# A hybrid decoder step on one core: token columns 264 apart again, an fp32 pass for the gate columns, later side work in the mixer, and the key store on GpSimd

## The chip, the cores and the metric

The kernel runs on one core of one Trainium2 chip. The metric is the device time of one execution in microseconds. Before the change it was 1625.5 us, the median of 3 runs from 1624.05 to 1628.57. One of the executions was also profiled; it took 1624.23 us, of which 1622.3 us lie between its first and its last instruction (the span).

## The reference

One layer of a hybrid decoder is computed for 264 tokens: 256 of a prompt and 8 samples with a cached past of 2048 positions each. D is 2048.

```
proj  = x @ w_in                      # 7184 columns: DeltaNet q,k,v,z; 16 gate columns (beta, decay); MoBA q,k,v
beta  = sigmoid(proj[ba]);  g = -exp(a_log) * softplus(proj[aa] + dt_bias)
group A: conv(4) + silu, l2norm, gated delta rule in chunks (8 heads x 128), rmsnorm * silu(z)
group B: each query takes the 3 best past key blocks of 256 by q . mean(k), softmax over them and its own block
x = LN(ALPHA*x + concat(A, B) @ w_out)
x = LN(ALPHA*x + cross_attention(x, memory 256 tokens) @ w_o)      # 4 heads
x = LN(ALPHA*x + (silu(x@w1a) * (x@w1b)) @ w2)                     # hidden 5632
```

The layer's keys and values, the conv edge and the DeltaNet states are outputs too. Everything is fp32.

## The kernel before, in words

**Products in two parts.** Activations lie with the features on the 128 partitions, as 16 chunks of 264 tokens (KC = 16, T = 264). Every activation and weight is split into a rounded part and a rest (`xh`, `xl`; `wh`, `wl`), both in a format that TensorE takes in one pass. A *unit* is one 128x2048 slice of weights against all tokens: for each chunk k it issues `wh*xh`, `wh*xl`, `wl*xh`, that is 48 matmuls into one PSUM bank (`products`, `unit`, lines 519 to 537). The stages are: 8 units of queries ("q"), 48 mixer units (32 "a", of which each fourth is a MoBA key head, then 16 "b": 8 MoBA values, 8 z gates), 16 of the output projection ("out"), 4+4+4+4 around cross attention, then the FFN in three rounds (w1a 32, w2a 16, w1b 32, w2b 16, w1c 24, w2c 16).

**The weight pipeline.** SyncE loads 1 MB of raw weights into one of two slots once the slot is free (`load_unit`), ScalarE rounds it into `wh` (`upper`, line 505), VectorE subtracts (`lower`, line 510), TensorE multiplies. Each engine takes its work in program order; everything else is written by hand between these steps.

**Layout of the activations.** `xh` and `xl` are allocated with 266 columns a chunk; all stages but w1a read 264 of them. In w1a the first LayerNorm scale and bias columns of the second norm are carried as columns 264 and 265 (`RH`, `RL`): chunks 0 to 3 come from `rx`, the other 12 from the wide `xh`, `xl`. The FFN's inner activations `gh`, `gl` are allocated with 264 columns a chunk.

**The opening.** Query unit 0 works on weights and tokens that arrive in four parts. Then unit 1, then the 16 gate columns as 48 matmuls of 16 weight columns (`abh`, `abl`), unit 2, three transposes of the result, unit 3 and so on. SyncE loads K pages of the samples (512 KB each, a ring of 8) behind the weights of units 2 and 3; pages 6 and 7 wait for the gate columns (`wait(sp, s_pe, "ab")`), as their room is that of `abh` and `abl`.

**Work beside the mixer units.** `beside(u, k)` is called behind chunk k of mixer unit u, `behind(u)` behind the unit. Units 0 to 31 carry the K page scores (line 2099: 32 query columns against 128 positions, four pages in the four column quarters of the array) and the delta rule (`delta`). From unit 32 (KEY_UNITS) on: the samples' block choice (`pick_blocks`, `gather_blocks`, `largest`, `probabilities` on VectorE), prompt attention for one head a unit (`head_turn` and `head_values` at k = 1 and 5, `value_turn`, `head_scores`), and 16 groups of page values (`groups_at`, `page_values`). A group takes 24 V pages of 64 KB; SyncE issues 12 and GpSimd the other 12 (`load_values`, line 604), in a ring of three groups. Units 43 and 44 end with the sample states (`state_rows`), unit 46 has the sum for the samples' RMS norm.

**The hand-over to "out".** SyncE's order at the end is: V pages of group 15, weights 44, states of samples 0 to 3, a wait for the last `dn_prompt` store, states 4 to 7, weights 45, 46, the rows `u_scratch`, weights 47, a wait for the key store, the residual `xf` (2 MB), weights 48 (the first of w_out) and 49. ScalarE issues the stores of keys and values, edge and conv state in unit 42. Behind unit 47 ScalarE rounds the mixed heads into `xh` (chunks 8 to 15 from `qb`, then 0 to 7 from `pj`), VectorE makes `xl`, and the first "out" unit takes chunks 8 to 15 and then 0 to 7.

The functions that the change touches:

## Time and profile before

| | |
|---|---|
| median of 3 runs | 1625.5 us |
| the profiled execution | 1624.23 us, span 1622.3 us |
| TensorE matmuls busy | 1555.7 us, 96% of the span |
| TensorE weight loads busy | 1508.0 us, 93% |
| VectorE, ScalarE, GpSimd busy | 932.6, 645.5, 189.6 us |
| granted TensorE clock, mean | 0.993 |
| moved by DMA | 365.2 MB, 225 GB/s over the span |

A matmul's duration in this profile (about 0.28 us) is longer than the distance between two starts, as matmuls are pipelined. So the pace of a stage is read from the distance of starts: first and last start of one line in a window, divided by the number of intervals. A line issues one of the three matmuls of a chunk, so one interval of a line is three matmuls, and 16 intervals are a unit. "PEclk" is the granted TensorE clock: 1.00 is 2.4 GHz, 0.5 is 1.2 GHz. In a timeline row, the bracket holds the idle time before the instruction and what ended it.

### The profile page before, as it was taken

The numbers are of one execution on the slowest core, as the hardware profiler recorded it, in microseconds if no ns is written. First come the engines' busy times: TensorE is split into PE (matmuls) and PEld (weight loads), VectorE is DVE, ScalarE is ACT, GpSimd is POOL, SyncE is SP. The second block draws the span as 40 slices with busy tenths as digits, with TensorE's granted clock in tenths as the row PEclk, the third lists the DMA queues.
The fourth block names the chain that finished last, engine by engine and source line by source line (L and its number), as shares of the span: only waits on it lengthen the run. The fifth ranks groups of instructions, "written<-read, shape, count | busy, mean of one in ns | idle before, by whom it ended". The sixth has DMA issues, their size and how long they took to land.

```text
span 1622.3 us, 36189 instructions
## 1 busy us (share of the span) xinstructions
PE 1555.7 (96%) x14693; PEld 1508.0 (93%) x14693; DVE 932.6 (57%) x1121; ACT 645.5 (40%) x753; POOL 189.6 (12%) x290
## 2 busy tenths in 40 slices
PE   7999999999989878999999999999999999999996
PEld 6999999999878778998899999999999999999996
DVE  3445656557744346675487666666666644444566
ACT  3434343342513534454454333444333333333344
POOL 0000202011598501000100000000011000000000
PEclk9999999999999999999999999999999999999998
DMA  8488879776788977554755554555776655554453
GB/s 328 168 328 316 333 255 368 265 302 230 209 249 253 311 253 299 181 169 170 256 185 182 176 178 167 182 181 193 244 259 239 211 197 181 177 177 170 164 183 116
DMA packets 104418, 365.16 MB, mean 225 GB/s; under 512 B 14369, under 2 KB 48490, under 8 KB 77290
## 3 DMA queue, kind: packets, MB, share of 16 engines
q1 hardware_dynamic: 89682, 322.66, 57.0%
q0 software_dynamic: 12528, 37.24, 6.8%
q10 hardware_dynamic: 2096, 3.70, 0.7%
q8 instruction: 79, 1.29, 0.3%
q14 instruction: 33, 0.27, 0.0%
HBM read 353.27 MB, written 10.47 MB: 224 GB/s over the span
## 4 chain that ended last, share of the span: by engine, by line
PE 76%; issue 8%; DVE 4%; ACT 4%; DMA 3%; POOL 2%; SPq 2%; POOLq 1%; ACTq 0%; DVEq 0%
PE psum_g L525 21%; PE psum_g L526 21%; PE psum_g L527 21%; PE M L2099 3%; PE M L2114 3%; DVE wl L510 2%; ACT wh L505 2%; DMA raw<-w_in_t 1%; PE M L525 1%; PE M L526 1%; PE M L527 1%; PE psum_g L2404 1%; DMA raw<-w_out_t 1%; POOL pj L604 1%; SPq L672 1%
## 5 line engine op out<-in xcount | busy, mean ns | idle before, releaser
L525 PE MATMUL psum_g<-xh,wh 128*128 128x264 f32 (+1 forms) x2440 | 718.4, 294 | 27.7 <-DVE wl L510 13.3
L526 PE MATMUL psum_g<-xl,wh 128*128 128x264 f32 (+1 forms) x2440 | 700.9, 287 | 0.0
L527 PE MATMUL psum_g<-xh,wl 128*128 128x264 f32 (+1 forms) x2440 | 697.5, 286 | 0.0
L510 DVE TENSOR_TENSOR wl<-raw,wh 128x2048 fp32r<-128x2048 f32 (+1 forms) x223 | 504.6, 2263 | 319.8 <-ACT wh L505 319.0
L505 ACT CAST wh<-raw 128x2048 fp32r<-128x2048 f32 (+1 forms) x223 | 418.3, 1876 | 268.5 <-PE psum_g L527 206.2
L525 PEld LDWEIGHTS psum_g<-xh,wh 128*128 128x128 f32 x2440 | 463.5, 190 | 43.1 <-issue 26.0
L526 PEld LDWEIGHTS psum_g<-xl,wh 128*128 128x128 f32 x2440 | 464.4, 190 | 3.4 <-issue 3.2
L527 PEld LDWEIGHTS psum_g<-xh,wl 128*128 128x128 f32 x2440 | 463.1, 190 | 0.0
L525 PE MATMUL psum_g<-gh,wh 128*128 128x264 f32 x704 | 200.3, 285 | 0.2 <-DVE wl L510 0.2
L527 PE MATMUL psum_g<-gh,wl 128*128 128x264 f32 x704 | 199.4, 283 | 0.0
L526 PE MATMUL psum_g<-gl,wh 128*128 128x264 f32 x704 | 199.4, 283 | 0.0
L525 PEld LDWEIGHTS psum_g<-gh,wh 128*128 128x128 f32 x704 | 132.5, 188 | 0.6 <-DVE wl L510 0.4
L526 PEld LDWEIGHTS psum_g<-gl,wh 128*128 128x128 f32 x704 | 132.7, 188 | 0.0
L527 PEld LDWEIGHTS psum_g<-gh,wl 128*128 128x128 f32 x704 | 132.0, 187 | 0.0
L2099 PE MATMUL M<-kring,pj 128*32 128x128 f32 x1536 | 61.9, 274 | 1.6 <-DMA sraw<-cache_k_t 1.6
L2114 PE MATMUL M<-chain 128*128 128x128 f32 x448 | 60.6, 276 | 0.7 <-POOL chain L782 0.7
L2099 PEld LDWEIGHTS M<-kring,pj 128*32 128x32 f32 x1536 | 53.9, 110 | 7.3 <-issue 5.0
L845 POOL DMA_DIRECT2D out_dn_sample<-state x8 | 7.2, 904 | 447.7 <-DVE state L2010 447.7
L2114 PEld LDWEIGHTS M<-chain 128*128 128x128 f32 x448 | 55.2, 191 | 2.3 <-issue 1.1
L1265 ACT ACTIVATE sg<-psum_g 128x264 f32<-128x264 f32 x28 | 11.0, 393 | 113.8 <-PE psum_g L527 113.8
L604 POOL DMA_DIRECT2D pj<-cache_v x102 | 54.9, 539 | 10.9 <-issue 6.7
L782 POOL TENSOR_TENSOR chain<-chain,C 128x512 f32<-128x512 f32 x28 | 42.1, 1505 | 112.6 <-PE M L2114 70.5
(430 smaller groups left out, 1652.9 us busy)
## 6 DMA issues: line engine op xcount, KB each, us to landing
raw<-w_t SPq DMA_DIRECT2D x88, 1024.0 KB, 4.8
raw<-w_in_t SPq DMA_DIRECT2D x55, 1024.0 KB, 7.2
kring<-cache_k_t SPq DMA_DIRECT2D x96, 512.0 KB, 5.3
sraw<-cache_k_t SPq DMA_DIRECT2D x32, 512.0 KB, 6.5
raw<-w_out_t SPq DMA_DIRECT2D x16, 1024.0 KB, 5.0
raw<-w2a_t SPq DMA_DIRECT2D x16, 1024.0 KB, 4.8
raw<-w2b_t SPq DMA_DIRECT2D x16, 1024.0 KB, 4.8
raw<-w2c_t SPq DMA_DIRECT2D x16, 768.0 KB, 4.2
```

The source lines that it names most:

```text
L505: nc.scalar.copy(wh[:, u % 2, 0:nk], raw[:, u % 2, 0:nk]).then_inc(hi_done, 1)
L510: eng.tensor_tensor(wl[:, u % 2, 0:nk], raw[:, u % 2, 0:nk], wh[:, u % 2, 0:nk].bitcast(F32), ALU.subtract).then_inc(raw_used, 1)
L525: nc.tensor.matmul(out, hi_w, x_hi(k), start=(k == order[0]), stop=False)
L526: nc.tensor.matmul(out, hi_w, x_lo(k), start=False, stop=False)
L527: last = nc.tensor.matmul(out, lo_w, x_hi(k), start=False, stop=(k == order[-1]))
L604: eng.dma_start(v_pages[s][:, t], a["cache_v"][0, ds(pages[6 * n_ + t], 1), :, h].rearrange("a t d -> t (a d)"))\
L672: sp.dma_start(state_half(b, s), a["state_dn"][0, b, 4 * s:4 * s + 4].rearrange("h d e -> d h e"))\
L782: nc.gpsimd.tensor_tensor(cm, at0, over(mask), ALU.mult).then_inc(b_pool.sem, 1)
L1265: nc.scalar.activation(sg[:], psum_g[:, 0, 0:T], ACT.Silu).then_inc(psum_free, 1)
L2099: last = nc.tensor.matmul(M[rows:rows + 32, pg // 4, (pg % 4) * P:(pg % 4 + 1) * P], qz[:, b + 4 * (p % 2), h], k_slot(m)[:, h * P:(h + 1) ...
L2114: last = nc.tensor.matmul(out(w), lhs(w), rhs(w), start=True, stop=True)
L2404: last = nc.tensor.matmul(psum_g[:, t], m[:, 4 * u + k, t * P:(t + 1) * P], w_at(w, k), start=(u == 0 and k == 0 and w is wh and m is mem_ ...
```

## The change

1. `xh` and `xl` are [128, 16, 264] again. The two extra columns of w1a get their own layout: chunks 0 to 4 in `rx`, chunks 5 to 15 in the tail of `xh` and `xl`, all 272 columns (1088 bytes) apart.
2. The gate columns are computed behind query unit 0, from the unsplit fp32 tokens and weights, as 16 matmuls of 32 weight columns, four at a time in the four column quarters (16 of the 32 columns are wanted in each); three fp32 matmuls with a selection matrix sum the quarters and transpose. The split `abh`, `abl` and its ScalarE and VectorE steps go, with SyncE's wait for "ab". K pages 0 to 7 are loaded two at a time behind the weights of units 3 to 6.
3. Page value groups come half a unit later (group 0 behind unit 35, group 15 within unit 43). `head_turn` goes from k = 1 to 3, `head_values` from 5 to 6, the probabilities' transposes from 5 to 9. On VectorE, `gather_blocks(6, 8)`, `largest` and the `spread`s come behind `lower`. GpSimd's `level(3, 0)` and `level(3, 1)` come one V group earlier.
4. SyncE loads weights 35, 38 and 45 one step earlier. The stores of keys and values, edge and conv state are issued by GpSimd, behind the last V group.
5. The RMS sum goes from unit 46 to unit 47, behind its third chunk. Unit 47 takes chunks 8 to 15 first, so ScalarE rounds the new chunks 8 to 15 into `xh` during unit 47; their rests come on VectorE before `gated(7)`.

```diff
-        xh_wide = sb("xh", [P, KC, T + 2], F32R)
-        xl_wide = sb("xl", [P, KC, T + 2], F32R)
-        xh, xl = xh_wide[:, :, 0:T], xl_wide[:, :, 0:T]
+        xh = sb("xh", [P, KC, T], F32R)
+        xl = sb("xl", [P, KC, T], F32R)
-        rx = sb("rx", [P, 2, 4, T + 2], F32R, sF)
+        rx = sb("rx", [P, 2, 5, T + 8], F32R, sF)
-            group = 2 * (u - KEY_UNITS - 3) + end
+            group = 2 * (u - KEY_UNITS - 3) + end - 1
-        RH = lambda k: rx[:, 0, k] if k < 4 else xh_wide[:, k]
+        WIDE, FIRST_WIDE = T + 8, 5
+        wide_h, wide_l = (x[:].rearrange("p k n -> p (k n)")[:, KC * T - (KC - FIRST_WIDE) * WIDE:KC * T]
+                          .rearrange("p (k n) -> p k n", n=WIDE) for x in (xh, xl))
+        RH = lambda k: rx[:, 0, k, 0:T + 2] if k < FIRST_WIDE else wide_h[:, k - FIRST_WIDE, 0:T + 2]
...
 # SyncE
-                    if m == K_RING - 2:
-                        wait(sp, s_pe, "ab")
-                if u in (2, 3):
-                    load_pages(u - 2)
+                if 3 <= u < 7:
+                    half = u - 3
+                    load_pages(half // 2, range(2 * (half % 2), 2 * (half % 2) + 2))
...
             load_states(0, 4)
+            ahead(45)
             sp.wait_ge(s_out, 64)
             sp.wait_ge(v_used, 14)
             load_states(4, 7)
             sp.wait_ge(v_used, 15)
             load_states(7, 8)
-            ahead(45)
             ahead(46)
 # GpSimd, behind the last V group and the memset of zk
+            pool.wait_ge(v_used, 15)
+            pool.wait_ge(psum_free, 4 * turn + FIRST_Z + 2)
+            wait(pool, a_pool, "edge", STAGES["a"][1] - 1)
+            for name, tile in (("kv", kv), ("edge", edge)):
+                pool.dma_start(o[name], tile[:]).then_inc(e_out, 16)
+            pool.dma_start(o["conv_kept"], a["state_conv"][0, :, 1:3]).then_inc(conv_kept, 16)
 # ScalarE, unit 47 (before: behind its last chunk)
+                    wait(act, w_dve, "out")
+                    for g in range(2):
+                        wait(act, f_pe, f"read{2 + g}")
+                        nc.scalar.copy(xh[:, 8 + 4 * g:12 + 4 * g], qb[:, 4 * g:4 * g + 4]).then_inc(f_act.sem, 1)
 # VectorE, at the start of w1a
+            dve.wait_ge(mem_out, 32)
             first_sum(xf, fsum[:])
 # TensorE
+            def ab_products(i):
+                for g in range(4):
+                    k = 4 * i + g
+                    c = k - (g == 3)
+                    last = nc.tensor.matmul(M[32 * g:32 * g + 32, 0, 0:T], ab_columns[:, 16 * c:16 * c + 32], x_in[:, k],
+                                            start=(i == 0), stop=(i == 3), skip_group_check=True)
+            products(pe, psum_g[:, 0, 0:T], 0, lambda w, s, k: w[:, s, k], XH, XL, KC, before=quarter, done=mm_done)
+            pe.wait_ge(d_ab, 16)
+            for i in range(4):
+                last = ab_products(i)
+            last.then_inc(s_pe.sem, 1)
             unit(pe, turn, 1, XH, XL)
-            products(pe, M[0:16, 0, 0:T], 0, lambda w, s, k: (abh if w is wh else abl)[:, k], XH, XL,
-                     KC).then_inc(s_pe.sem, 1)
+            nc.tensor.matmul(M[:, 1, 0:16], abt[:, 0:P], absel, start=True, stop=True)
+            nc.tensor.matmul(M[:, 1, 16:32], abt[:, P:2 * P], absel, start=True, stop=True)
+            nc.tensor.matmul(M[0:8, 1, 32:48], abt[:, SEQ:T], absel, start=True, stop=True).then_inc(s_pe.sem, 1)
...
+                if u == UNITS - 1:
+                    unit(pe, turn, u, XH, XL, after=lambda k: beside(u, k), order=mixed, read=f_pe.sem, read_at=(11, 15))
```

## Rows read from the trace of the kernel before

**Rows 1.** The page, part 1: engine, busy us, share, instructions.
```profile
PE 1555.7 (96%) x14693; PEld 1508.0 (93%) x14693; DVE 932.6 (57%) x1121; ACT 645.5 (40%) x753; POOL 189.6 (12%) x290
```

**Rows 2.** Line 527 in windows 1110:1280, 1290:1380, 900:1000: count, durations (ns), first to last start.
```profile
L527 PE MATMUL psum_g<-xh,wl x457: 280/284/292, 1112.0 to 1280.0; 128*128 128x264 f32 x153
L527 PE MATMUL psum_g<-gh,wl x220: 281/283/288, 1300.6 to 1380.0; 128*128 128x264 f32 x110
L527 PE MATMUL psum_g<-xh,wl x203: 282/287/290, 899.8 to 999.8; 128*128 128x266 f32 x102
L527 PE MATMUL psum_g<-rx,wl x68: 282/286/286, 900.2 to 996.1; 128*128 128x266 f32 x68
```

**Rows 3.** Timeline of the opening, TensorE, ScalarE, VectorE, SyncE: start, us, engine, line.
```profile
20.15 0.39 PE L525 MATMUL psum_g<-xh,wh 128*128 128x264 f32 x1 [2.28 <-DVE wl L510]
22.91 1.90 ACT L505 CAST wh<-raw 128x2048 fp32r<-128x2048 f32 x1 [4.55 <-DMA raw<-w_in_t]
33.62 0.37 ACT L882 COPY kv<-M 16x264 f32<-16x264 f32 x1 [5.39 <-PE M L527]
39.50 0.39 ACT L873 ACTIVATE qb<-psum_g 128x264 f32<-128x264 f32 x1 [3.70 <-PE psum_g L527]
24.84 2.29 DVE L510 TENSOR_TENSOR wl<-raw,wh 128x2048 fp32r<-128x2048 f32 x1 [4.41 <-ACT wh L505]
34.66 16.03 SPq L500 DMA_DIRECT2D raw<-w_in_t  x4
```

**Rows 4.** The chain that ended last, first page score burst: start, us, what.
```profile
79.63 1.89 PE M L2099 x64
```

**Rows 5.** Stretches: us, busy (count) of PE, PEld, DVE, ACT, POOL, then PEclk, DMA, GB/s.
```profile
20.20:27.90 7.70, 7.70 (x51) 7.62 (x52) 2.52 (x2) 1.96 (x2) 0.00 (x0) 0.78 0.96 367
426.20:439.00 12.80, 12.55 (x84) 11.05 (x85) 6.77 (x13) 3.06 (x9) 10.08 (x20) 0.87 0.89 269
596.00:607.10 11.10, 8.60 (x56) 8.38 (x56) 5.29 (x6) 5.66 (x8) 0.00 (x0) 0.85 0.69 264
```

**Rows 6.** Waits of TensorE, 400 to 660 us: total us, times, longest.
```profile
PE psum_g L525 <- DVE wl L510: 7.7, 5, 3.0
PE M L2212 <- DVE kring L1560: 5.5, 5, 1.9
PE M L2217 <- ACT kring L1014: 4.9, 4, 2.5
PE M L2309 <- ACT sconv L1073: 3.4, 1, 3.4
```

**Rows 7.** Line 604, GpSimd's V page loads: count, durations (ns), first to last start.
```profile
L604 POOL DMA_DIRECT2D pj<-cache_v x102: 535/537/607, 421.4 to 552.7; - x102
```

**Rows 8.** Timeline of the hand-over, SyncE, ScalarE, TensorE.
```profile
569.03 0.18 ACT L934 ACTIVATE C<-psum_g 128x8 f32<-128x8 f32 x1 [2.77 <-PE psum_g L527]
571.96 1.30 SPq L500 DMA_DIRECT2D raw<-w_in_t  x2
578.79 1.90 ACT L505 CAST wh<-raw 128x2048 fp32r<-128x2048 f32 x1 [9.30 <-DMA raw<-w_in_t]
588.65 0.36 SPq L500 DMA_DIRECT2D raw<-w_in_t  x1
589.12 0.36 SPq L712 DMA_DIRECT2D xf<-x_t  x1
589.53 8.73 SPq L500 DMA_DIRECT2D raw<-w_out_t  x2
610.26 0.36 PE L525 MATMUL psum_g<-xh,wh 128*128 128x264 f32 x1 [3.17 <-DVE xl L1699]
```

**Rows 9.** DMA issues: queue, count, KB each, us to landing.
```profile
out_kv<-kv ACTq DMA_DIRECT2D x1, 2112.0 KB, 8.5
mem_in<-mem_t POOLq DMA_DIRECT2D x1, 2048.0 KB, 8.5
out_dn_prompt<-chain POOLq DMA_DIRECT2D x4, 128.0 KB, 6.2
```

More of the change, by code:

```diff
@@ L517, in lower_next, with products @@
             lower(dve, turn, u + 1, nk) if u < 3 else lower(dve, turn + 1, 0, nk)
-        def products(pe, out, s, w_at, x_hi, x_lo, nk, before=lambda k: None, after=lambda k: None, done=None, order=()):
+        def products(pe, out, s, w_at, x_hi, x_lo, nk, before=lambda k: None, after=lambda k: None, done=None, order=(),
+                     read=None, read_at=()):
             order = tuple(order) or tuple(range(nk))
@@ L529, in products, with unit @@
                     last.then_inc(done, 1)
+                if k in read_at:
+                    last.then_inc(read, 1)
                 after(k)
             return last
-        def unit(pe, turn, u, x_hi, x_lo, width=T, nk=KC, before=lambda k: None, after=lambda k: None, order=()):
+        def unit(pe, turn, u, x_hi, x_lo, width=T, nk=KC, before=lambda k: None, after=lambda k: None, order=(),
+                 read=None, read_at=()):
             pe.wait_ge(raw_used, turn * 4 + (u + 3))
@@ L536, in unit @@
             products(pe, psum_g[:, u % 2, 0:width], u % 2, lambda w, s, k: w[:, s, k],
-                     x_hi, x_lo, nk, before, after, mm_done, order)
+                     x_hi, x_lo, nk, before, after, mm_done, order, read, read_at)
         def unit_done(eng, turn, u):
@@ L807, in _ @@
             values(2, (3,))
-            level(3, 0)
-            for group in range(3, 9):
+            level(3, 1)
+            values(3)
+            for group in range(4, 9):
                 values(group)
@@ L1645, in _ @@
                     score_rows()
-                if u + 1 <= UNITS:
-                    lower(dve, turn, u + 1)
+                lower(dve, turn, u + 1)
+                if u == KEY_UNITS + 3:
+                    spread(0)
+                    nc.vector.tensor_copy(pown.rearrange("p b h -> p (b h)"), M[:, 0, 384:448]).then_inc(e_dve.sem, 1)
+                elif 0 < u - KEY_UNITS - 3 < NSAMP:
+                    spread(u - KEY_UNITS - 3)
                 step(2)
@@ L1663, in _ @@
                     gather_blocks(3, 6)
+                elif u == KEY_UNITS + 2:
+                    gather_blocks(6, BLOCKS)
+                    largest()
                 elif u == KEY_UNITS + 5:
@@ L2257, in beside @@
                     delta(p, 4 * r + k // 4)
+                if k == 3 and 0 <= j - 1 < H:
+                    head_turn(j - 1)
+                elif k == 6 and 0 <= j - 1 < H:
+                    head_values(j - 1)
                 if k == 1:
-                    if 0 <= j - 1 < H:
-                        head_turn(j - 1)
                     if u == KEY_UNITS + 1:
@@ L2271, in beside @@
                 elif k == 5:
-                    if 0 <= j - 1 < H:
-                        head_values(j - 1)
-                    if u == KEY_UNITS + 3:
-                        wait(pe, e_dve, "norm")
-                        for t in range(6):
-                            last = nc.tensor.transpose(M[:, 0, t * 64:(t + 1) * 64], probs[:, t * P:(t + 1) * P], ident[0:64, 0:64])
-                        last.then_inc(e_pe.sem, 1)
-                        wait(pe, e_dve, "diag")
-                        nc.tensor.matmul(M[:, 0, 384:448], const("ones", 64), own_diag, start=True, stop=True).then_inc(e_pe.sem, 1)
                     if u == UNITS - 4:
@@ L2290, in beside @@
                 elif k == 9:
+                    if u == KEY_UNITS + 3:
+                        wait(pe, e_dve, "norm")
+                        for t in range(6):
+                            last = nc.tensor.transpose(M[:, 0, t * 64:(t + 1) * 64], probs[:, t * P:(t + 1) * P], ident[0:64, 0:64])
+                        last.then_inc(e_pe.sem, 1)
+                        wait(pe, e_dve, "diag")
+                        nc.tensor.matmul(M[:, 0, 384:448], const("ones", 64), own_diag, start=True, stop=True).then_inc(e_pe.sem, 1)
                     if 0 <= j < H:
@@ L2324, in _ @@
                     norms(i)
-                unit(pe, turn, u, XH, XL, after=lambda k: beside(u, k))
+                if u == UNITS - 1:
+                    unit(pe, turn, u, XH, XL, after=lambda k: beside(u, k), order=mixed, read=f_pe.sem, read_at=(11, 15))
+                else:
+                    unit(pe, turn, u, XH, XL, after=lambda k: beside(u, k))
                 behind(u)
```

96 lines of the change are left out of this document (38 added, 58 removed).

## The prediction

> **What bounds the kernel now.** I read four views in this order. The page's first part first: TensorE's matmuls are busy 96% of the span and its weight loads 93% [rows 1], so a gain has to be a faster pace of TensorE or one of its few pauses. Second, the pace of one line in long windows [rows 2]. In w1b, w1c the third matmul of a chunk starts 457 times in 168.0 us: 368.4 ns a chunk, 5.895 us a unit. In w2b, same weight tiles, same 264 columns, but tokens from `gh`: 220 times in 79.4 us, 362.6 ns a chunk, 5.80 us a unit. In w1a (266 columns) 203 + 68 = 271 records in 100.0 us: 370.4 ns, 5.93 us a unit. Third, the waits of TensorE, which lie in the opening and between 400 and 660 us: 21.5 us in the four groups shown [rows 6] and a few smaller ones. Fourth, the timeline of the two places that the change rearranges: the opening [rows 3], and V pages and hand-over to "out" [rows 7, 8].
>
> **Columns 264 apart.** The two paces of 264-column units differ by 0.095 us (2.0 ns a matmul), with nothing waiting in either window. What differs is the tile that streams: `xh`, `xl` have chunks 1064 bytes apart, `gh`, `gl` 1056 bytes. So the starts of `gh` chunks all are multiples of 32 bytes from the first, those of `xh` only of 8. I take it that this is the cause, and that `xh` at 1056 gets the pace of `gh`. Lower bound of the gain 0 (the cause is another one, such as where the tiles lie), upper 0.095 us a unit. I take the upper, as these are the nearest rows. Where nothing but TensorE sets the pace: 56 units of w1b, w1c: 5.3 us. w1a goes to 1088 bytes apart, still 266 columns: the same 2 ns on 48 x 32 matmuls, 3.0 us (bounds 0 and 4.2, the pace of `gh` with no price for two columns). Of the 32 "a" units I count 23 (2.2 us): the first nine are paced by the K pages too, of which TensorE once waited for one, so what they gain comes back as a longer wait. "out", xq, xo are 24 units, of which some wait for weights behind the memory loads: 1.6 us. Queries and "b" are inside the terms below. Sum 12.1 us.
>
> The Trainium skill speaks against this term: "TensorE: Matmul & The Clock Gate", section "Back-to-back issue gap", makes the distance of matmuls a function of the number of columns alone, N/2.4 ns and 2.5 ns more, without regard to where they lie. By it 264 columns cost 112.5 ns wherever they come from and this term is 0. The rows show 122.8 and 120.9 ns for the same N, so this case's trace departs from it; the rule is kept below as a rival.
>
> **The opening.** Before: unit 0 ends at 17.87, TensorE idles 2.28 us for the weights of unit 1, and starts at 20.15 [rows 3]. The clock is then granted at 0.78 on average over the 7.7 us of unit 1, where it is 1.00 in the stretches without a pause [rows 5]; that is the lower level (1.2 GHz) for some 3.4 us and costs 1.7 us. Unit 1 ends at 27.9, the gate columns at 33.6, unit 2 at 39.5.
> After: 16 fp32 matmuls in four column quarters. A score burst is built alike, 32 fp32 matmuls of 128 columns in quarters, 1.89 us [rows 4]; with 264 columns and half as many, 1.89 x 264/128 / 2 = 1.95 us. They fit into the pause of 2.28 us, so they cost nothing; if they ran one after the other (7.8 us) they would cost 5.5 us. Unit 1 starts at 20.2 and, if the filled pause keeps the clock up, ends at 26.0. Three small matmuls, an estimated 0.45 us as for the three transposes they replace. Unit 2 then needs its own weights: raw landed at 22.9, rounding 1.90 us to 24.8, the rest 2.29 us to 27.1 [rows 3]. So it runs 27.2 to 33.0 instead of 33.7 to 39.5: 6.5 us, and the clock decides only 0.6 of these. Everything behind follows: ScalarE's chain of gate functions starts from unit 2's end as before. The load of unit 4's weights, held until 34.66 by the wait for "ab" [rows 3], goes out at 27; K pages in pairs spread 4 MB over four units. I add 0.3 us for the five later query units at the new pace: 6.8 us (bounds 1 and 8).
>
> **Units 32 to 43.** Between units 34 and 35 TensorE waits 3.0 us for weights [rows 6], because VectorE does `gather_blocks` and `largest` ahead of `lower`. After, `lower` follows ScalarE at once: 0.8 us is left. But `largest` is then 6 us later, the exponentials behind it too, and ScalarE's next rounding stands behind these; the transposes of the probabilities, even at k = 9, wait some 1.4 us for them. The clock dip behind the pause (0.87 over 12.8 us [rows 5]) should go. Net 1.9 us. `head_turn` waits 5.5 us and `head_values` 4.9 us in all [rows 6]; two chunks (0.74 us, and a delta step of about 0.9 before it) later the first mostly vanishes, but where ScalarE is late the second keeps its time, one chunk later: together 4 to 8 us. V groups half a unit later take away the last wait for a page and waits around `spread` (2 us more).
> This would be over 10 us, but GpSimd caps it. Its V page loads (192, of which the row has the first and the last) run without pause from 421.4 to 552.7 [rows 7], and none of them is removed or made faster; it starts as much earlier as the work before it, 8.9 us (6.8 + 2.2), no more. In the time base of before (everything ahead taken out), the last page lands at 554.2. Its group, 24 fp32 matmuls against a burst's 32 in 1.89 us [rows 4], ends at 555.6; 8 chunks and the rest of unit 43 follow to 559.4, where it was 569.0 [rows 8].
>
> **The hand-over,** in the same time base. State rows 1.9, unit 44 6.2: 567.5. Its second row burst waits for the states of samples 4 to 7. These still start behind the last `dn_prompt` store, which GpSimd issues behind its last V load and which takes 6.2 us [rows 7, 9], at 560, but into queues that are no longer full of the key store: landed at 568.5, rows to 570.4. Weights 45, 571.96 before, because they stood behind the states [rows 8], are there; ScalarE's wait of 9.3 us for them goes. Unit 45: its turn at k = 9 waits for rows that VectorE copies only behind the next `lower` (weights 46 land at 572): to 577.2, 3.1 us; end 579.4. Unit 46 to 585.3. Weights 47 go out at 578.7 (588.65 before [rows 8]), ready 587.3: unit 47 to 593.6, with no wait for the RMS sum (3.4 before [rows 6]). Weights 48 stand behind the 2 MB of `xf` and land at 592.5, then ScalarE has: rounding 1.9, Ln and Exp with two table loads 3.2, two copies 2.1, and VectorE's rest 1.2. So "out" starts at 599.9 and waits 1.2 us more for chunks 0 to 7. Before, 610.26 [rows 8]: 9.2 us earlier. The pause of 6 us will bring the clock down as other pauses of over 2 us did (0.85 in the stretch before "out" [rows 5]): 1.7 us back. Gain from unit 32 to "out": 7.5 us (bounds 1 and 12; units 32 to 47 at the new pace are in it).
>
> **Free.** The key store on GpSimd's queue: ScalarE saves 1 us in unit 42; the wait for it on SyncE is only reached near 579, 24 us behind its issue. A 2 MB transfer from the same queue took 8.5 us, as did the store from ScalarE's [rows 9]. The wait for `mem_out` in w1a: those stores were issued stages before. If the cover goes, each costs what it is late, one to one.
>
> **Sum.** 12.1 + 6.8 + 7.5 = 26.4 us off 1624.2 of the profiled execution (span 1622.3 and 1.9 around it): 1597.8. The median of the runs stood 1.3 above that execution: 1599.
>
> **Rivals.**
> A, the spacing does nothing: a matmul's time goes by its columns, and the two paces have another cause, such as the place of the tiles. Then 12.1 are missing, and 0.3 in the opening: 1611.5. (The rule of the Trainium skill above says so.) For: the streams differ in place as well as in spacing. Against: 2 ns in every window [rows 2]. 10%.
> B, the hand-over is bound by bytes and ends where it did: states, keys, four weights and `xf` are moved in the same 50 us in another order, and weights 46 land no earlier. Then 1 of 7.5 is left: 1605.5. For: ScalarE waited 9.3 us for weights with the queues full [rows 8]. 20%.
> C, all goes well there: GpSimd's cap does not bite and the clock stays up: 12 us instead of 7.5: 1594.5. 16%.
> D, slower. The key store in GpSimd's software queue crawls. SyncE waits for it ahead of `xf` and weights 48. It has 24 us of cover over its start; from there each us is on the path. To lose all of 26 us it must take over 50 us against 8.5 [rows 9]: say 60 gives 1636. 3%.
> E, the opening gives only 1 to 3 us, as the quarters do not overlap on 264 columns: 1604. 6%.
> My forecast holds the other 45%.
>
> About 0.3% (5 us) is what a measurement of this kernel can tell from no change. Range 1591 to 1609: from C's better side, through B and E, short of A. Faster 0.95, same 0.02, slower 0.03.
>
> **What would show it.** w1b units at 5.80 and w1a at 5.84 us; first start of unit 1 near 20.2, of unit 2 near 27.2, with the gate matmuls 1.95 us long; unit 35 within 1 us of 34's end; GpSimd's loads still without pause for 131 us; "out" starting some 18 us (8.9 + 7.5 and the clock) before 610. Wrong if w1b stays at 5.89 (A), if weights 46 are what unit 46 waits for (B), or if SyncE sits at the key store (D).

## The result, and the profile after

The changed kernel takes 1617.91 us (median of 5 runs, 1610.99 to 1619.90) against 1628.57 before (5 runs beside it, 1624.05 to 1629.70): a ratio of 0.9932, interval 0.9905 to 0.9959. It is faster, by 11 us where 26 were forecast, and lies outside the range of 1591 to 1609. The profiled execution took 1618.02 us, span 1616.0; before 1624.23 and 1622.3. So the two profiled executions differ by 6.2 us only, and what is read from the traces below adds up to that, not to 11.

The page's first part: TensorE is busy for the same share as before [rows 1], and for 11 us less in sum.

```profile
PE 1544.8 (96%) x14680; PEld 1498.1 (93%) x14680; DVE 932.9 (58%) x1123; ACT 644.8 (40%) x752; POOL 192.2 (12%) x293
```

Line 521 (527 before [rows 2]) in the same three windows; minimum, median and maximum duration in ns, first to last start:

```profile
L521 PE MATMUL psum_g<-xh,wl x468: 281/283/286, 1110.5 to 1279.8; 128*128 128x264 f32 x156
L521 PE MATMUL psum_g<-gh,wl x232: 281/283/286, 1296.1 to 1379.8; 128*128 128x264 f32 x116
L521 PE MATMUL psum_g<-xh,wl x187: 281/287/292, 900.0 to 999.0; 128*128 128x266 f32 x187
L521 PE MATMUL psum_g<-rx,wl x82: 283/284/289, 904.1 to 999.7; 128*128 128x266 f32 x82
```

In w1b and w1c 169.3 us over 467 chunks is 362.5 ns, 5.80 us a unit (5.895 before). In w1a 269 records in 99.7 us is 372.0 ns, 5.95 us a unit, where 5.84 was forecast and 5.93 was before.

The opening, timeline of TensorE (the first three rows and the last) and of ScalarE (start, us, engine, line), against [rows 3]:

```profile
17.40 1.99 PE L2069 MATMUL M<-pj,kv 128*32 128x264 f32 x32
20.05 0.39 PE L519 MATMUL psum_g<-xh,wh 128*128 128x264 f32 x1 [0.66 <-DVE wl L503]
27.16 0.39 PE L519 MATMUL psum_g<-xh,wh 128*128 128x264 f32 x1 [0.55 <-DVE wl L503]
...
33.69 1.28 ACT L890 ACT_TABLE_LOAD   x1
35.22 1.28 ACT L892 ACT_TABLE_LOAD   x1
37.00 1.89 ACT L498 CAST wh<-raw 128x2048 fp32r<-128x2048 f32 x1
...
41.27 0.39 PE L519 MATMUL psum_g<-xh,wh 128*128 128x264 f32 x1 [2.23 <-DVE wl L503]
```

The gate products take 1.99 us inside the old pause, and units 1 and 2 start at 20.05 and 27.16: as forecast. But ScalarE then does two table loads for the gate functions, 1.28 us each, ahead of rounding the weights of unit 4, which had landed at 34.0, and TensorE stands still for 2.2 us at 39.0.

The waits of TensorE from 400 to 660 us (total, times, longest), against [rows 6]:

```profile
PE M L2264 <- DMA chain<-state_dn: 8.0, 1, 8.0
PE M L2133 <- POOL chain L781: 6.7, 1, 6.7
PE psum_g L519 <- DVE wl L503: 5.6, 4, 2.1
PE psum_g L519 <- ACTq L942: 3.4, 1, 3.4
PE M L2231 <- DVE kring L1564: 2.9, 5, 1.2
PE M L2250 <- DMA pj<-cache_v: 2.6, 2, 1.5
```

The waits that the change aimed at are smaller or gone; two new ones head the list. Their places in the timeline, with the row that answers to [rows 7] first (GpSimd's V loads, first to last start) and then those for [rows 8]:

```profile
L604 POOL DMA_DIRECT2D pj<-cache_v x102: 537/537/607, 416.5 to 547.9; - x102
```
```profile
450.49 7.04 POOL L604 DMA_DIRECT2D kring<-cache_v  x12 [0.69 <-issue]
457.55 1.27 POOL L781 TENSOR_TENSOR chain<-chain,C 128x512 f32<-128x512 f32 x1
458.87 1.44 PE L2133 MATMUL M<-chain 128*128 128x128 f32 x5 [6.72 <-POOL chain L781]
...
548.33 13.09 SPq L671 DMA_DIRECT2D chain<-state_dn  x8
549.99 0.57 POOL L822 DMA_DIRECT2D out_kv<-kv  x1
565.70 3.27 PE L2264 MATMUL M<-chain,kring 128*16 128x128 f32 x64 [8.05 <-DMA chain<-state_dn]
568.39 1.90 ACT L498 CAST wh<-raw 128x2048 fp32r<-128x2048 f32 x1 [10.25 <-DMA raw<-w_in_t]
```

GpSimd's stream of V loads is 131.4 us long as before (131.3) and starts 4.9 us earlier, as the work ahead of it does. A mask that TensorE's triangular solve needs (part of the delta rule, line 781) stands behind twelve V loads in GpSimd's queue, and TensorE waits 6.7 us for it. States 0 to 3, issued at 548.3 where before it was 548.4, are waited for until 565.7. A transfer reports its landing in 16 parts; none of the parts of these eight transfers lands between 554.7 and 559.3. By the DMA packets that start in that time, GpSimd's queue moves 1.73 MB, the key store above all, and SyncE's queue 0.11 MB.

The lead is lost on SyncE's queue too. Its V page loads (first to last start) before, in the kernel after, and in e9 below, which has the new opening with the old order of the mixer:

```profile
L604 SPq DMA_DIRECT2D pj<-cache_v x72: 332/333/1752, 412.8 to 547.5; - x72
L604 SPq DMA_DIRECT2D pj<-cache_v x72: 332/333/1461, 407.9 to 547.9; - x72
L602 SPq DMA_DIRECT2D pj<-cache_v x72: 332/333/1434, 405.6 to 540.6; - x72
```

These loads stand ahead of the states. In the kernel after they start 4.9 us earlier and end 0.4 us later; with the old order of the mixer they move with the lead (7 us).

The new pauses have the lower clock level behind them. Four stretches of the kernel after (us, busy time and count of PE, PEld, DVE, ACT, POOL, then granted clock, DMA share, GB/s), against [rows 5]:

```profile
38.90:46.20 7.30, 5.07 (x30) 4.93 (x29) 5.07 (x6) 2.29 (x2) 0.00 (x0) 0.77 0.81 299
452.00:463.00 11.00, 4.28 (x46) 3.55 (x48) 1.85 (x4) 0.00 (x0) 10.39 (x19) 0.69 0.91 268
557.50:568.50 11.00, 2.95 (x58) 2.24 (x60) 0.00 (x0) 0.56 (x3) 0.00 (x0) 0.69 1.01 319
603.00:610.00 7.00, 3.59 (x18) 3.62 (x19) 4.40 (x8) 5.27 (x7) 0.00 (x0) 0.76 0.47 153
```

Between its first 20 us and its last 16, the clock was granted at 1.2 in place of 2.4 GHz for 31 us of this execution, and for 14 us before. Half of the difference, 8.5 us, is an upper bound of the work lost, as TensorE also stood waiting in some of these stretches.

### The profile page after: what moved, and what is told of

Same layout as the page of the kernel before. It is cut to its first block, busy times and chain, and to the rows that moved or that the text cites. A ratio compares the mean times of both kernels' runs of the same rounds, so it can differ in the third digit from the quotient of the medians.

```text
span 1616.0 us, 36184 instructions
## 1 busy us (share of the span) xinstructions
PE 1544.8 (96%) x14680; PEld 1498.1 (93%) x14680; DVE 932.9 (58%) x1123; ACT 644.8 (40%) x752; POOL 192.2 (12%) x293
## 4 chain that ended last, share of the span: by engine, by line
PE 74%; SPq 6%; DVE 5%; issue 5%; ACT 4%; DMA 4%; POOL 1%; POOLq 0%; ACTq 0%; DVEq 0%
PE psum_g L519 21%; PE psum_g L520 20%; PE psum_g L521 20%; PE M L2118 3%; SPq L604 3%; PE M L2133 3%; DVE wl L503 2%; ACT wh L498 2%; SPq L671 1%; DMA raw<-w_out_t 1%; PE psum_g L2427 1%; DMA raw<-w_in_t 1%; PE M L519 1%; PE M L520 1%; PE M L521 1%
## 5 line engine op out<-in xcount | busy, mean ns | idle before, releaser
L519 PE MATMUL psum_g<-xh,wh 128*128 128x264 f32 (+1 forms) x2414 | 708.9, 294 | 25.4 <-DVE wl L503 10.9
L520 PE MATMUL psum_g<-xl,wh 128*128 128x264 f32 (+1 forms) x2414 | 688.6, 285 | 0.0
L521 PE MATMUL psum_g<-xh,wl 128*128 128x264 f32 (+1 forms) x2414 | 688.0, 285 | 0.0
L519 PEld LDWEIGHTS psum_g<-xh,wh 128*128 128x128 f32 x2414 | 458.5, 190 | 41.5 <-issue 25.8
L520 PEld LDWEIGHTS psum_g<-xl,wh 128*128 128x128 f32 x2414 | 458.9, 190 | 3.1 <-issue 2.9
L521 PEld LDWEIGHTS psum_g<-xh,wl 128*128 128x128 f32 x2414 | 456.8, 189 | 0.0
```

What stands on the lines that cost most here:

```text
L519: nc.tensor.matmul(out, hi_w, x_hi(k), start=(k == order[0]), stop=False)
L520: nc.tensor.matmul(out, hi_w, x_lo(k), start=False, stop=False)
L521: last = nc.tensor.matmul(out, lo_w, x_hi(k), start=False, stop=(k == order[-1]))
```

## Experiments

The expectations count units through: n 0 to 7 are the queries, n 8 to 55 the mixer's (unit 43 of the prediction is n 51), n 56 the first of "out"; their "out starts, 623.4" is the end of n 57. The columns are the ends of units in the profiled execution of each kernel, in us, then the time from the end of n 42 to that of n 57, the median of the timed executions and its ratio to before (e6 and e8 ran once):

```
                     n 4    n 17    n 42    n 50    n 52    n 57   42 to 57   median   ratio (interval)
before              53.6   151.9   423.2   558.2   578.5   623.5    200.3
after               49.0   148.3   418.4   544.9   575.5   623.4    205.0    1617.9   0.9932 (0.9905-0.9959)
e1_layout           55.0   154.1   425.1   560.9   581.3   627.6    202.6    1618.8   0.9944 (0.9926-0.9962)
e9_opening          47.0   145.5   416.7   552.4   574.0   620.3    203.7    1616.3   0.9929 (0.9907-0.9951)
e18_open_gates      44.7   142.1   412.2   549.0   570.7   614.9    202.7    1612.8   0.9919 (0.9900-0.9938)
e2_wide280          48.7   145.8   415.9   542.5   573.6   617.8    201.9    1616.3   0.9938 (0.9921-0.9955)
e3_levels           48.8   149.8   420.1   553.5   578.9   626.3    206.3    1615.9   0.9925 (0.9907-0.9944)
e4_order            48.7   146.5   416.9   582.8   602.0   647.2    230.3    1641.1   1.0085 (1.0068-1.0102)
e6_quarter_states   47.3   143.8   414.8   541.3   567.8   610.9    196.1    1607.4
e8_half_v           47.3   146.9   417.1   551.4   584.1   629.1    212.0    1624.1
e7_gates            44.8   142.9   414.7   541.5   571.8   617.9    203.2    1613.3   0.9915 (0.9898-0.9931)
e10_fill            48.7   145.5   415.5   540.1   571.7   616.8    201.3    1616.3   0.9941 (0.9924-0.9957)
e11_split           47.3   145.0   415.1   550.0   580.4   625.0    209.9    1623.5   0.9988 (0.9975-1.0001)
e13_split12         48.9   146.5   416.8   546.7   575.6   622.2    205.4    1619.3   0.9953 (0.9935-0.9972)
e14_store_late      48.7   147.5   417.6   544.2   567.9   620.3    202.7    1616.8   0.9945 (0.9923-0.9967)
e15_gates_store     44.7   143.9   414.4   540.9   563.8   617.3    202.9    1611.4   0.9914 (0.9893-0.9934)
e16_all             44.6   142.3   412.6   542.1   568.5   621.3    208.7    1617.7   0.9951 (0.9934-0.9968)
e17_keys_early      44.7   142.0   412.1   538.8   565.5   612.6    200.5    1609.9   0.9903 (0.9883-0.9923)
```

**The layout alone, and w1a 1120 bytes apart.** e1 is the kernel before with `xh`, `xl` contiguous, `rx` and the wide chunks as in the change. e2 is the kernel after with

```diff
-        WIDE, FIRST_WIDE = T + 8, 5
+        WIDE, FIRST_WIDE = T + 16, 5
```

> The kernel before with the layout alone: xh, xl contiguous (chunks 1056 B apart), the raw tokens of w1a 1088 B apart, nothing else of the change. Theory S (the matmul distance goes by where the moving chunks lie): units of w1b, w1c 5.80 us (5.89 before), of w1a 5.95 (5.93), out/xo 5.81; from w1a to the end some 4.5 us less, in all 6 to 9 us below the kernel before (ratio 0.9945 to 0.996), with the waits between 400 and 620 us as they were. Rival R1 (another part of the change made the pace): w1b stays at 5.89 and the time at 1.000.

> The kernel after with the raw tokens of w1a 280 columns (1120 B) apart instead of 272 (1088 B), still 266 columns read. Theory S64 (chunks whose starts are all multiples of 64 B, as at 1088 B, cost more than such at 1056 or 1120 B, where every second start is an odd multiple of 32 B): units of w1a go from 5.95 to 5.84 us, 3.5 us off the time (ratio to after 0.998, to before 0.991). Rival R2 (266 columns cost 124 ns a matmul wherever they lie): w1a stays at 5.95 and the time is that of after.

In e1 a unit of w1b and w1c takes 5.80 us and one of w1a 5.95: the layout makes the pace, and gives 0.56% of the change's 0.68%. In e2 w1a stays at 5.95, so the 1088 bytes are not at fault.

**The disputed cost by itself.** e5 and e12 add series of 135 matmuls behind the last sum, 45 triples (high, low, high) as in a unit, each series with a source line of its own.

> The kernel after, with sixteen series of 135 products (high, low and high again, as in a unit) behind its last sum, each on a line of its own in the source, so the time is some 260 us longer. Columns read, bytes from chunk to chunk, first byte: 264 at 1056, 1064, 1072, 1088, 1120, at 1056 from byte 8 and from byte 32; 266 at 1064, 1088, 1120, and at 1088 from byte 32; 256 at 1056 and 1024; 264 and 256 at one place; 264 at 1056 once more. Theory L (starts that are multiples of 32 B are cheap, 8 B ones cost 2 ns, and a 266-column row costs 3 ns over a 264-column one at any distance): 264 gives 120.9 ns at 1056, 1072?, 1088, 1120 and from byte 32, 122.8 at 1064 and from byte 8; 266 gives 124 at each. Rival N (columns alone count): all of 264 within 0.5 ns of each other, 266 0.8 ns more, 256 3.3 ns less.

> The kernel after with fourteen other series of 135 products behind its last sum. Theory K (the distance of two matmuls goes by the pieces of 32 B that the moving row touches, 33 of them 120.7 ns, 34 of them 124.1, 32 of them 118.0): 264 columns at 1056 B 120.7; 258 and 260 from byte 0 (33 pieces) 120.7; 260 from byte 16 (still 33) 120.7; 260 from byte 24 (34) 124.1; 262 from byte 16 (34) 124.1; 256 from byte 16 (33) 120.7; 264 from byte 16 (34) 124.1; 272 at 1120 B (34) 124.1 and from byte 16 (35) 127.5; 248 (31) 115.3 to 118; 240 (30) 112 to 118; 266 at 1120 B 124.1; 264 again 120.7. Rival C (columns count one by one, and a start off 32 B costs 3 ns): 258 from 0 118.8, 260 from 16 122 or more, 260 from 24 the same as from 16, 272 at 1120 B 124.1.

First starts of six series of e5 (264 columns with chunks 1064 and 1072 bytes apart; at 1056 from byte 8 and from byte 32; then 266 columns at 1064 and at 1088):

```profile
1615.39 0.29 PE L2543 MATMUL M<-xh,wh 128*128 128x264 f32 x1
1631.94 0.28 PE L2544 MATMUL M<-xh,wh 128*128 128x264 f32 x1
...
1681.18 0.29 PE L2547 MATMUL M<-xh,wh 128*128 128x264 f32 x1
1697.93 0.28 PE L2548 MATMUL M<-xh,wh 128*128 128x264 f32 x1
1714.25 0.28 PE L2549 MATMUL M<-xh,wh 128*128 128x266 f32 x1
1731.02 0.29 PE L2550 MATMUL M<-xh,wh 128*128 128x266 f32 x1
```

The difference of two starts over 135 is the distance of two matmuls: (1631.94 - 1615.39) / 135 = 122.6 ns. The first series of each probe, 264 at 1056, holds one distance of 315 ns at its start and comes to 122.0 with it, 120.6 without; the table has the same series run again at the end. All of them:

```
e5   264 at 1056  120.6   at 1064  122.6   at 1072  121.5   at 1088  121.4   at 1120  121.7
     264 at 1056, from byte 8  124.1   from byte 32  120.8   always the same chunk  120.0
     266 at 1064  124.2   at 1088  124.2   at 1120  124.1   at 1088 from byte 32  123.7
     256 at 1056  118.0   at 1024  119.9   always the same chunk  119.9
e12  at 1056: 240  112.2   248  115.2   258  120.3   260  120.0   264  120.7
     at 1056 from byte 16: 256  118.5   260  119.1   262  121.3   264  121.4   260 from byte 24  121.8
     at 1120: 266  124.1   272  125.4   272 from byte 16  124.8
```

So the same 264 columns cost 120.0 to 124.1 ns by their addresses, and rival N falls. 266 columns cost 124 at every distance tried, 3.5 more than 264 at 1056 and 1.3 less than 272. Theory L is right for 264 at 1064 and for 266 columns, but a start 8 bytes off costs 124.1 and not 122.8, and 1072 and 1088 cost 0.8 to 0.9 more than 1056. The counting of 32-byte pieces (theory K) falls: 264 from byte 16 touch 34 pieces and cost 121.4, not 124.1. Rival C falls as well: 258 columns cost 120.3, not 118.8. Which rule holds stays open. The Trainium skill, "TensorE: Matmul & The Clock Gate", section "Back-to-back issue gap", gives N/2.4 + 2.5 ns for a matmul without the cost of its weight load, without regard to addresses; an estimate by it is 102.5 to 115.8 ns for 240 to 272 columns. No run here agrees with it: those took 112.2 to 125.4.

**GpSimd's masks ahead, SyncE's old order.** e3 puts the masks of the last pair ahead of the V loads that they stood behind (`level(3, 2)` in front of `values(4)`, and so on). e4 has SyncE's weights one V group later, as before the change (part of its edit):

```diff
-            ahead(38)
             for group in range(3, 15, 2):
                 values(group)
                 values(group + 1)
-                ahead(39 + (group - 3) // 2)
+                ahead(38 + (group - 3) // 2)
             values(15)
+            ahead(44)
```

> The kernel after with GpSimd's masks of levels 2 to 6 of the last pair ahead of the V loads that they stood behind (level 2 ahead of group 4). Both theories: the pause of 7.0 us at 452 goes (under 1 us left), and unit 45 (24.8 us) falls to 15 to 17. Theory M (masks in GpSimd's queue are a cost of their own): out starts 6 to 9 us earlier than after's 623, time 1610. Theory Y (V pages and states are bound by their bytes, so that any lead is given back at the states): TensorE's wait for states 0 to 3 grows from 8 to 13 us or more, and out starts within 2 us of after's.

> The kernel after with SyncE's weight loads one V group later again, as in the kernel before (ahead(38) behind groups 3 and 4, ..., ahead(44) behind group 15), ahead(45) still in front of states 4 to 7. Theory O (the early ahead() makes SyncE stand at a weight slot while V pages wait): V group 15 and states 0 to 3 are issued 3 us or more earlier than 548.3, the waits for V pages (1.4 and 1.8) go, that for the states falls from 8.0 to under 5; time 1612 to 1614. Theory Y (bytes): states 0 to 3 land within 1.5 us of 565.7, the time is after's within 2 us.

In e3 the stall of 6.7 us goes (1.2 us are left), and TensorE waits 15.3 us for V pages: GpSimd's stream is 139.6 us long, since it now stands at masks (3.4 us at 464 once). n 50 ends 8.6 us later than in the kernel after, n 57 2.9 us later, and the median is that of the kernel after within the intervals: theory Y as far as the time goes. e4 is the opposite of theory O. TensorE's page groups, half a unit later, now stand behind weights that stand behind the next pages. The waits of SyncE from 400 to 600 us, then of ScalarE from 470 to 600:

```profile
SPq L604 <- PE M L2250: 33.1, 7, 7.2
```
```profile
ACT wh L498 <- DMA raw<-w_in_t: 30.6, 5, 7.0
```

The new order of SyncE is no cost but a must: without it the changed kernel is 23 us slower.

**Bytes or issues.** e6 loads one head of four of each half state; e8 the first 64 of 128 tokens of each V page.

> The kernel after, but of the eight samples' states only one head of four of each half is loaded (1 MB in place of 4 MB, the same 16 issues); the rest of the slots holds what lay there. Theory Y (the hand-over is bound by bytes): the wait of 8.0 us for states 0 to 3 falls to under 3, weights 46 and 47 land earlier, out starts 7 us or more before 623.4. Rival I (bound by the order of issues and their waits): states still land within 3 us of 565.7, and out starts within 3 us of after's.

> The kernel after, but of each V page only the first 64 of 128 tokens are loaded (32 KB in place of 64 KB; 384 issues as before). Theory Y: the stretch from unit 43 to 52 was bound by bytes: GpSimd's loads take less than 110 us (131.9), units 45 to 52 fall by 10 us or more together, and out starts 12 us or more earlier. Rival Q (GpSimd's and SyncE's issues and what stands between them bind it): its loads still take about 130 us, and out starts within 4 us of after's.

In e8 DMA share and rate fall, and GpSimd's stream of loads does not get shorter. A window of the kernel after, the same of e8, and e8's loads:

```profile
480.00:500.00 20.00, 19.66 (x250) 18.37 (x243) 12.62 (x18) 4.31 (x9) 17.60 (x30) 1.00 0.88 248
```
```profile
480.00:500.00 20.00, 19.84 (x234) 18.72 (x234) 11.77 (x17) 4.30 (x9) 18.46 (x32) 1.00 0.62 155
```
```profile
L604 POOL DMA_DIRECT2D pj<-cache_v x102: 522/522/634, 415.1 to 546.9; - x102
```

It is 131.8 us long with half the bytes: that stream is bound by its issues (rival Q). SyncE took 468 ns for an issue of 64 tokens where one of 128 takes 333; its last V load starts at 562.0 in place of 547.9, and n 42 to 52 take 167.0 us in place of 157.1. So SyncE's issues pace this stretch as well, and e8 does not show GpSimd's to do it alone. e6 is the other half: 3 MB less, the wait for states 0 to 3 is 2.6 us, and n 57 ends 12.5 us earlier, of which 3.6 were there at n 42 already; it took 1607.4 in its one run. So behind the V pages bytes bind (DMA share 1.00 from 530 to 570 in the kernel after).

**Sharing the issues.** e11 and e13 give SyncE one of GpSimd's twelve loads of each group; e13 reads all twelve page numbers in one go and uses eleven.

> The kernel after with one of GpSimd's twelve V loads of each of the groups 3 to 15 issued by SyncE (which has twelve as well), so 11 to 13; same pages, same bytes. Theory Q (GpSimd's queue, 0.59 us a load, is what paces units 43 to 52): its loads end 7 to 8 us earlier than 548.4, states 0 to 3 and everything behind up to 6 us earlier, out starts 4 to 7 us earlier, time 1611 to 1614. Theory Y (bytes from 520 on): loads end earlier, but states 0 to 3 land within 2 us of 565.7 and out starts within 2 us of 623.4. Rival S (SyncE is as full): its own loads end later than 548.4 by 3 us or more, out starts later.

> As e11_split (one of GpSimd's twelve V loads of a group goes to SyncE), but GpSimd reads all twelve page numbers in one go and uses eleven. Theory Q (GpSimd's issues pace units 43 to 52): 7.6 us a group in place of 8.2, its stream 124 us in place of 132, units 42 to 52 take 148 to 151 us in place of 155 to 158, out starts 5 us or more earlier. Rival Y (states, keys and weights behind it are bound by bytes): the stream is shorter, but what is won is waited for again at states 0 to 3, and units 42 to 52 still take 155 us or more. Rival S (SyncE and the ring of three groups): GpSimd waits for TensorE's groups and its stream is still 130 us or more.

GpSimd's reads of page numbers, e11 and then e13, and e13's loads on either queue:

```profile
L600 POOLq TENSOR_LOAD <-C x14: 1416/2498/2546, 432.5 to 549.9; - x14
```
```profile
L600 POOLq TENSOR_LOAD <-C x15: 801/808/1423, 429.8 to 532.2; - x15
L608 POOL DMA_DIRECT2D pj<-cache_v x97: 535/535/605, 414.9 to 539.6; - x97
L608 SPq DMA_DIRECT2D pj<-cache_v x77: 332/333/1347, 406.0 to 554.5; - x77
```

Eleven numbers took 2.5 us a group, twelve 0.8; so e11 is a test of that and not of theory Q. (The eleven also start one number later than the twelve; whether the count or the start makes the difference no run shows.) In e13 GpSimd's stream is 124.7 us in place of 131.4, as theory Q has it, but SyncE's last V load starts 6.6 us later, at 554.5, TensorE waits 7.1 us for a page, and n 42 to 52 take 158.8 us in place of 157.1. That is rival S as e11's text has it (SyncE is as full); what e13's text expects of rival S, a stream of 130 us or more, did not come. One load in twelve is too much to shift.

**The key store.** e14 makes it wait for states 0 to 3; e15 is e14 with the edit of e7 (below); e16 adds that of e13; e17 is e15 with the keys' half stored early, at 403 in its trace.

```diff
+            pool.wait_ge(d_state[0], 16 * 8)
             for name, tile in (("kv", kv), ("edge", edge)):
                 pool.dma_start(o[name], tile[:]).then_inc(e_out, 16)
```

> The kernel after with GpSimd's key store waiting for the landing of states 0 to 3. Theory K2 (the store, put on GpSimd's queue by the change, lies in front of the states' transfers): the transfer of 6.1 us is gone, states 0 to 3 land by 560 to 561 (565.7), TensorE waits for them 2 to 4 us in place of 8 and its clock stays up behind it, unit 52 takes 11 to 13 us in place of 17.8, and out starts 3 to 6 us earlier: 1612 to 1615. Rival B2 (bytes: the store only comes later and holds states 4 to 7 or the weights for units 53 to 57 instead): unit 52 falls, units 53 to 57 rise by as much, out within 2 us, time that of after.

> The gate functions ahead (e7_gates) and the late key store together. If both carry: 3 us from the one and 3 to 6 from the other, 1608 to 1611 (ratio to before 0.989 to 0.990). If what is behind V and states is bound by bytes: as e7_gates, 1613.

> e15_gates_store with the split of e13_split12 as well. If theories Q and K2 both hold: 1602 to 1607, the best of all. If the bytes of the hand-over bind: no better than e15_gates_store, 1609 to 1613.

> e15_gates_store with the keys' half of the store (1 MB of 2.1) issued by GpSimd at 409, ahead of its V loads, where the DMA engines are busy for 0.4 to 0.5 of the time, and only the values' half behind states 0 to 3. Theory Y (hand-over bound by bytes): 1 MB at some 300 GB/s is 3.5 us less between the last V page and out; TensorE waits for states 4 to 7 under 5 us (7.5), out starts 2 to 4 us earlier than in e15 (617.3), time 1607 to 1610. Rival I (order and waits bind, not bytes): time within 1.5 us of e15's 1611.4, or more where the early store delays the page numbers.

DMA issues from 540 to 570 us (KB each, us to landing) of the kernel after, then of e14:

```profile
chain<-state_dn SPq DMA_DIRECT2D x10, 256.0 KB, 6.9
kring<-state_dn SPq DMA_DIRECT2D x4, 256.0 KB, 6.4
```
```profile
chain<-state_dn SPq DMA_DIRECT2D x10, 256.0 KB, 4.7
kring<-state_dn SPq DMA_DIRECT2D x4, 256.0 KB, 10.2
```

In e14 states 0 to 3 land at 559.5 in place of 565.7 and n 52 takes 8.7 us in place of 17.8; from 550 to 560 SyncE's queue moves 3.02 MB, against 1.08 in the kernel after. Then TensorE waits 7.5 us for states 4 to 7, beside which the store now lies, and n 53 takes 18.7 in place of 11.8. That is rival B2: the same bytes, one place later. e17 takes 1 MB out of the stretch; the longest wait for states, 7.2 us in e15, becomes two:

```profile
PE M L2269 <- DMA chain<-state_dn: 3.6, 1, 3.6
PE M L2269 <- DMA pj<-state_dn: 2.2, 1, 2.2
```

n 42 to 57 take 200.5 us in place of 202.9. Its 1609.9 is the best time of all, though its interval overlaps those of e7 and e15. e16 has SyncE's late loads again and is as slow as the kernel after, which is neither of its two expectations.

**The opening, the gates, the pauses.** e9 is e1 with the opening. e7 puts ScalarE's gate functions ahead of its wait for unit 2 (the cut below is its edit); e18 is e9, with the old mixer and hand-over, and that edit. e10 puts idle fp32 products into three pauses.

```diff
-            queries(2)
+            upper_next(act, turn, 2)
             wait(act, s_dve, "ab")
...
             nc.scalar.activation(a_log, a_log, ACT.Exp).then_inc(s_act.sem, 1)
+            unit_done(act, turn, 2)
+            nc.scalar.mul(qb[:, 2], psum_g[:, 0, 0:T], SCALE).then_inc(psum_free, 1)
             queries(3)
```

> The kernel before with the layout and the opening (gate columns as fp32 products in column quarters, K pages in pairs behind weights 3 to 6), its mixer and hand-over untouched. Theory F (each part carries to the end): 4 to 6 us below e1_layout (1618.8): 1613 to 1615, ratio to before 0.991. Theory Y (what is won ahead of unit 43 comes back as waits for V pages, states and weights): the same lead at unit 42 as in after (4.9 us over before), but out starts within 2 us of e1_layout's, ratio 0.993 to 0.9955.

> The kernel after with ScalarE's gate functions (two table loads, 3.6 us) ahead of its wait for the end of unit 2, so that its rounding of unit 4's weights is not behind them. Both theories: the pause of 2.5 us at 38.9 goes (under 0.5 left) and units 0 to 4 end 2 to 4 us earlier than 48.99. Theory F (a gain of the opening carries): the same lead stands at unit 42 and at the end: 1614 to 1615.5. Theory Q (K and V loads set the pace later): at unit 18 or at out the lead over after is under 1 us, the time within 1.5 us of after's.

> The kernel before with the layout, the opening and the gate functions ahead, but its old mixer, V groups and hand-over (key store on ScalarE). Theory Y (units 42 to out are set by the queues, in either order of the mixer): the time of e7_gates, which has the new mixer as well, within 2 us: 1611 to 1615. Rival X (the new mixer gives what its steps promised, hidden so far by the spread of the runs): 3 us or more above e7_gates: 1616 or more.

> The kernel after with idle fp32 products (identity by identity) put in front of the last mixer unit (10), of out unit 0 (15) and out unit 1 (9), where TensorE stood 2.4, 3.7 and 2.1 us; nothing else changed. Theory H (those pauses bring the clock to its lower level for 3.3 us each, at 596, 606 and 616): it stays up, each unit behind them takes 1.6 us less, out's unit 1 ends 3 to 5 us earlier than 623.4, time 1613 to 1615. Rival W (the weights for the next unit come when they come, and what a faster unit wins is waited for): at most one of the three gives something, time within 1.5 us of after's.

In e7 the rounding for unit 4 starts at 33.5 in place of 37.0, and n 4 takes 5.80 us in place of 9.85:

```profile
31.10 1.28 ACT L892 ACT_TABLE_LOAD   x1 [0.20 <-DVE kv L1336]
33.51 1.89 ACT L498 CAST wh<-raw 128x2048 fp32r<-128x2048 f32 x1
```

4.2 us are won by n 4, 3.6 are left at n 42, and the ratio falls from 0.9932 to 0.9915, 2.8 us: theory F, a gain ahead of n 42 carries, but the intervals overlap. e9 fits neither of its theories: in its trace n 57 ends 7.3 us earlier than in e1, more than theory Y allows, while its median is 2.5 us below e1's, less than theory F wants (e1's profiled execution, 1623.95 us, is its slowest); so how much of a lead at n 42 reaches the end is not shown. e18 has e7's edit with the old mixer and stands at 0.9919, and e9 (0.9929) stands where the kernel after does. By both pairs, what the change did in the mixer and the hand-over is worth nothing that these runs can tell from zero. In e10, with its pause filled, n 55 takes 8.4 us in place of 10.0, as the clock stays up; n 56 then takes 12.8 in place of 10.9, since the work of ScalarE and VectorE that it waits for is done no earlier. The time is that of the kernel after: rival W.

## Why the prediction was wrong

26.4 us were summed, 10.7 are there by the medians (6.2 by the two profiled executions). "Out" starts at 606.4, 3.9 us earlier than before, where some 18 were forecast. By steps:

- **264 columns 1056 bytes apart: right.** 5.24 us in w1b and w1c in the traces (5.3 forecast), 2.1 in out, xq and xo (1.6). Rival A falls: e1 has the pace by the layout alone. The reason given, starts that are multiples of 32 bytes, is not the whole rule: at 1088 bytes they are that too and cost 121.4 ns against 120.6.
- **w1a: wrong by 3.9 us.** The step "the same 2 ns on 48 x 32 matmuls, 3.0 us" took two more columns for 0.8 ns. They cost 3.5 (124.1 against 120.6), at any distance tried, so there was nothing to gain. w1a even lost 0.85 us, below the lower bound (0); the probes do not say why, as 266 columns cost 124.2 at 1064 bytes and at 1088.
- **The opening: right up to unit 2, wrong at unit 4, 1.8 us.** 4.65 us at the end of n 4 and 5.0 at that of the last query unit, in place of 6.8. "ScalarE's chain of gate functions starts from unit 2's end as before" was stated, and what stands behind that chain, the rounding for unit 4, was not followed. e7 took away the pause and gave 4.2 us at once.
- **The "a" units: right in half of the traces.** From n 4 to n 42 it is 369.6 us before; 366.8 to 368.1 in nine of the traces in the table that have the new layout, which is the forecast 2.2 us or near it, and 369.0 to 371.3 in the other eight, the kernel after's among them (it waits 2.4 us for a K page in n 17, with the lower clock behind it).
- **Units 32 to 43: the cap was right, its consequence not complete.** GpSimd's stream is 131.4 us and moved by the lead, which was 4.9 us and not the 8.9 of the prediction. n 43 and 44 fell by 5.8 us together, and n 51 ends 6.4 us earlier beyond the lead (9.6 forecast). Not seen: the masks share GpSimd's queue (6.7 us). e3 takes that wait away and makes the stream 8 us longer, at the same time; what the mask alone costs no run shows.
- **The hand-over: here the forecast failed.** "State rows 1.9, unit 44 6.2: 567.5" took states 0 to 3 as landed when TensorE comes at 559.4. In the trace of before the last part of them landed at 564.0, hidden only since TensorE came at 569. In the kernel after they land at 565.7 and are waited for 8.0 us, and everything behind stands in a stretch full of bytes. Two things keep them late. One is the key store beside them (e14: 559.5 without it). The other is SyncE's V loads ahead of them, which the new mixer stretches: the states are issued 130.0 us after the end of n 42 (129.1 to 132.3 in e2, e7 and e10), where with the old mixer it is 124.8 to 126.1 (before, e1, e9, e18). The prediction capped GpSimd's stream and did not ask about SyncE's. Which wait of SyncE's stretches it is not shown. "Free. The key store" was wrong as well: it was priced by what waits for it, not by what its 2 MB push back; moved behind the states it pushes the next ones (e14). n 42 to 57 take 200.3 us in the one execution of before (202.6 to 203.7 in e1, e9 and e18, which have its mixer), and 201.9 to 205.0 in the kernel after, e2 and e7: some 2.5 us longer than before, where 7.5 were to be gained. That is 10 of the missing 16 us; w1a's 3.9 and the opening's 1.8 are the rest.
- **A sum of the hand-over.** Weights 48 at 592.5 and the terms behind them (1.9, 3.2, 2.1, 1.2) make 600.9, not 599.9: by the prediction's own numbers the 7.5 us were 6.5, unless an overlap that it does not name was meant.
- **The clock.** Between the first 20 us and the last 16 the execution before has four stretches at 1.2 GHz, that of the changed kernel seven, each behind a pause; for the hand-over the prediction charged one (1.7 us).

Rival B named the right mechanism (bytes, the end stays where it was) and priced its loss too low, with 1 us still won. Its 1605.5 misses too, as w1a and the opening are short besides. D (a slow store) did not happen: 9.3 us to landing. Open stays the rule behind 266 columns, and how much of the 2.5 us is the clock and how much the order, or only the spread: the executions of the kernel after and of e2, which differ in w1a alone, are 3 us apart in this stretch.

## What to carry to other kernels

Before an engine is made to come earlier, list for each of its later waits when that transfer landed in the old trace. A wait of zero has a margin, and the gain ends at the smallest one, unless the transfer comes earlier too; so follow each queue that feeds it, not only the fullest one. A store that nobody waits for still costs the transfers that it lies beside; put it where the DMA share is low (0.4 to 0.5 at 380 to 420 us here), not where a queue happens to be free. A stream of small loads on one queue can be bound by its issues: halve the bytes once, and if it keeps its length, fewer bytes will not help; look at the issue times of that run as well, since they may change.

## What was not expected of the hardware

- The distance of two matmuls of 264 columns was 120.0 to 124.1 ns by the addresses of what streams, and 266 columns cost 3.5 ns more than 264 at the same start (e5).
- Reading eleven page numbers into registers took GpSimd 2.5 us (e11), twelve 0.8 (e13).
- SyncE's issue of a V page took 468 ns for 64 partitions (e8) and 333 for 128 (the kernel after).
